# Block compression of local keys and values: permuted token order, bias as a fifth row, three products per weight tile in place of six

## What was changed

The 512 tokens of `z` are stored by their offset modulo 16: the 32 tokens of one remainder stand side by side, so that the moving operand of a weight tile is contiguous. A fifth row is put between the key rows and the value rows of `z`; it holds the two biases at the places of the columns that `ck1` and `cv1` read, zeros elsewhere, and is built in `tmp` by a memset and two copies. Each weight tile has three products of 3 x 31 = 93 columns, one of which is the bias's.

```diff
-        z, cbt1 = pair(at, [4, T])
+        z, _ = pair(at, [5, T])
...
-        def pe_bank(c):
-
-            return (pO, pT)[c][:, 1, 0:1]
+        def z_row(q, j):
+
+            return z[q][:, j + j // 2, :].rearrange("p (r n) -> p n r", r=16)
+
+        def by_window(a):
+
+            return a.rearrange("p (n r) -> p n r", r=16)
...
-                ps = out_bank(s.o0)[:, 0:2 * NCMP].rearrange("p (a n) -> p a n", a=2)
-                bs = pe_bank(c)
+                ps = out_bank(s.o0)[:, 0:3 * NCMP].rearrange("p (a n) -> p a n", a=3)
                 for k in range(CL):
                     tau = s.tile(0, k)
                     wh, wl = weights(tau)
-                    rh, rl = (z[q][:, 2 * c:2 * c + 2, k:k + 16 * (NCMP - 1) + 1:16] for q in range(2))
-                    bh, bl = (pe_s[q][:, c * CL + k:c * CL + k + 1] for q in range(2))
+                    at = k % 16 * 32 + k // 16
+                    rh, rl = (z[q][:, 2 * c:2 * c + 3, at:at + NCMP] for q in range(2))
                     f, l = k == 0, k == CL - 1
-                    pe.matmul(bs, wh, bh, start=f, stop=False)
-                    pe.matmul(bs, wh, bl, start=False, stop=False)
-                    pe.matmul(bs, wl, bh, start=False, stop=l)
                     pe.matmul(ps, wh, rh, start=f, stop=False)
                     pe.matmul(ps, wh, rl, start=False, stop=False)
                     mm = pe.matmul(ps, wl, rh, start=False, stop=l)
...
-                hi(PL.r["z"] + j, z[0][:, j, :], src[:, j % 2, :])
-            hi(PL.r["pe"], pe_s[0], pcol("pe", 0, 64))
+                hi(PL.r["z"] + j, z_row(0, j), by_window(src[:, j % 2, :]))
+            hi(PL.r["pe"], z[0][:, 2, :], tmp[:, 3, :])
...
             norm("p2", to=rn)
+            link(dve.memset(tmp[:, 3, :], 0.0))
+            sync()
+            places = tmp[:, 3, :].rearrange("p (r n) -> p r n", r=16)
+            for c in range(2):
+                link(dve.tensor_copy(places[:, :, 30 * c:30 * c + 2], pcol("pe", c * CL, CL).rearrange("p (s r) -> p r s", s=2)))
+            sync()
             for j in range(4):
                 evict(S["kvc"], j, src[:, j % 2, :])
-                lo(PL.r["z"] + j, z[1][:, j, :], src[:, j % 2, :], z[0][:, j, :])
-            lo(PL.r["pe"], pe_s[1], pcol("pe", 0, 64), pe_s[0])
+                lo(PL.r["z"] + j, z_row(1, j), by_window(src[:, j % 2, :]), z_row(0, j))
+            lo(PL.r["pe"], z[1][:, 2, :], tmp[:, 3, :], z[0][:, 2, :])
...
-                link(dve.tensor_scalar(cst[:, c:c + 1], pe_bank(c), 1.0 / WS, None, ALU.mult))
+                at, b = (0, nc2) if c == 0 else (NCMP, NCMP - 1)
+                link(dve.tensor_scalar(cst[:, c:c + 1], ps[:, b:b + 1], 1.0 / WS, None, ALU.mult))
                 sync()
-                dve.tensor_scalar(tmp[:, 0, 0:nc2], ps[:, 0:nc2], 1.0 / WS, cst[:, c:c + 1], ALU.mult,
+                dve.tensor_scalar(tmp[:, 0, 0:nc2], ps[:, at:at + nc2], 1.0 / WS, cst[:, c:c + 1], ALU.mult,
                                   ALU.add).then_inc(evicted, 1)
```

More of the change, by code:

```diff
@@ L594, in build_program @@
         lse_cols = sb("lse_cols", [P, NQ, P], F16)
-        ARENA = 20800
+        ARENA = 20864
         arena = sb("arena", [P, ARENA])
@@ L673, in build_program @@
         hid16 = sq[:, 1, 0:3 * HD].bitcast(F16)
-        pe_s = [hid16[:, n * HD:(n + 1) * HD] for n in range(2)]
         hid = [hid16[:, (1 + n) * P:(2 + n) * P].rearrange("p (a b) -> p a b", a=2) for n in range(2)]
```

## The computation

```python
n_cmp = (s - CMP_LEN) // CMP_STRIDE + 1          # (512 - 32) // 16 + 1 = 31
starts = np.arange(n_cmp) * CMP_STRIDE
idx = starts[:, None] + np.arange(CMP_LEN)[None, :]

def compress(z, pe, w1, w2):
    blk = z[:, idx] + pe[:, None, :]
    hdn = jax.nn.gelu(jnp.einsum('bnlgd,lde->bnge', blk, w1))
    return hdn @ w2

kc = compress(k_c, pe_k, w1_k, w2_k)
vc = compress(v_c, pe_v, w1_v, w2_v)
```

## Where the time went without the edit

| what | before |
|---|---|
| median of 3 runs | 2107.4 us (2105.67 to 2107.81) |
| the profiled execution | 2105.47 us, span 2103.7 us |
| TensorE busy | 2032.1 us, 97% of the span |
| VectorE, ScalarE busy | 1186.5 us (56%), 810.0 us (39%) |
| from 1430 to 1437 us of the span | VectorE busy 6.86 of 7.00 us, granted TensorE clock 0.50, DMA share 1.13 |
| from 1425.2 to 1426.2 us, from 1428.2 to 1429.2 us | 17 and 16 matmuls, granted clock 1.00 and 0.50 |

### Profiler output for the unedited kernel

The page is one execution under the profiler, slowest core; times in us unless marked ns, Lnnn a source line. Parts: engine busy times, 40 slices in busy tenths (PEclk is TensorE's granted clock), DMA queues, the critical chain, the costliest instruction groups (busy, mean ns, idle before and its releaser), DMA issues. The chain is left out here.

```text
span 2103.7 us, 27645 instructions
## 1 busy us (share of the span) xinstructions
PE 2032.1 (97%) x10761; PEld 966.9 (46%) x10766; DVE 1186.5 (56%) x2179; ACT 810.0 (39%) x1476; POOL 38.5 (2%) x40
## 2 busy tenths in 40 slices
PE   7989999999999999999999999999999999999997
PEld 3444444444444444444444444447544444444443
DVE  5976744546554337776576623358766636864222
ACT  3447732323223222346343322235377743422220
POOL 2000000000000002000000000000000000000000
PEclk9989999999999999999999999997999999999998
DMA  6300223324333222312233333317100031433311
GB/s 203 111 1 1 61 91 105 98 69 135 106 100 110 91 90 78 113 50 78 63 110 110 100 110 94 107 31 242 41 1 1 25 96 36 147 105 109 106 41 40
DMA packets 52185, 179.19 MB, mean 85 GB/s; under 512 B 5984, under 2 KB 9696, under 8 KB 51680
## 3 DMA queue, kind: packets, MB, share of 16 engines
q1 hardware_dynamic: 52064, 177.51, 27.6%
HBM read 174.34 MB, written 2.10 MB: 84 GB/s over the span
## 5 line engine op out<-in xcount | busy, mean ns | idle before, releaser
L1745 DVE SCALAR_TENSOR_TENSOR w_lo<-w_raw,w_hi 128x1024 f16<-128x1024 f32 x317 | 385.3, 1220 | 166.1 <-ACT w_hi L1401 153.4
L1401 ACT ACTIVATE w_hi<-w_raw 128x1024 f16<-128x1024 f32 x317 | 331.0, 1048 | 271.5 <-PE pS L944 261.9
L942 PE MATMUL pS<-xx,w_hi 128*128 128x512 f16 x928 | 353.4, 381 | 1.4 <-DVE xx L1760 1.4
L944 PE MATMUL pS<-xx,w_lo 128*128 128x512 f16 x928 | 353.4, 381 | 0.0
L943 PE MATMUL pS<-xx,w_hi 128*128 128x512 f16 x928 | 353.3, 381 | 0.0
L942 PE MATMUL pS<-arena,w_hi 128*128 128x512 f16 x918 | 348.4, 380 | 2.1 <-DVE arena L1760 1.4
L944 PE MATMUL pS<-arena,w_lo 128*128 128x512 f16 x918 | 348.4, 380 | 0.0
L943 PE MATMUL pS<-arena,w_hi 128*128 128x512 f16 x918 | 348.4, 380 | 0.0
L1410 ACT ACTIVATE arena<-src 128x512 f16<-128x512 f32 x106 | 66.7, 630 | 321.2 <-DVE src L2396 164.0
L1816 DVE TENSOR_TENSOR tmp<-pS,rs 128x512 f32<-128x512 f32 x98 | 67.5, 689 | 138.0 <-PE pS L944 138.0
L944 PEld LDWEIGHTS pS<-xx,w_lo 128*128 128x128 f16 x928 | 90.9, 98 | 110.3 <-issue 1.6
(11 more groups left out here) (340 smaller groups left out, 2674.1 us busy)
## 6 DMA issues: line engine op xcount, KB each, us to landing
w_raw<-in_w SPq DMA_DIRECT2D x317, 512.0 KB, 3.6
X<-in_x SPq DMA_DIRECT2D x1, 2112.0 KB, 8.3
arena<-in_c SPq DMA_DIRECT2D x2, 1024.0 KB, 8.0
out_t<-X SPq DMA_DIRECT2D x8, 256.0 KB, 2.0
arena<-in_h SPq DMA_DIRECT2D x4, 256.0 KB, 14.6
arena<-in_h SPq DMA_DIRECT2D x2, 512.0 KB, 11.8
arena<-in_c SPq DMA_DIRECT2D x2, 256.0 KB, 2.8
arena<-arena SPq DMA_DIRECT2D x4, 128.0 KB, 2.6
```

Source lines behind the costliest of these rows:

```text
L942: pe.matmul(ps, wh, ah, start=f, stop=False)
L944: mm = pe.matmul(ps, wl, ah, start=False, stop=l)
L1401: act.activation(w_hi[:, u % WR, :], w_raw[:, u % RAW, :], ACT.Copy, scale=WS).then_inc(hi_split, 1)
L1745: dve.scalar_tensor_tensor(out=w_lo[:, u % WR, :], in0=w_raw[:, u % RAW, :], scalar=WS, in1=w_hi[:, u % WR, :], op0=ALU.mult, op1=ALU.subt ...
```

## Timing with the edit

Run time stayed within half a per cent, up by 0.33%.

The changed kernel takes 2113.8 us (median of 7 runs, 2113.19 to 2115.48) against 2107.4 us before (7 runs, 2105.56 to 2108.22): a ratio of 1.0033, with a 95% interval of 1.0024 to 1.0043. It is slower by 6.4 us. The profiled execution took 2114.16 us, with a span of 2112.4 us; the one before lies at the low end of its runs, so that the spans differ by more than the medians do.

A forecast was written before the change was run, and what follows sets the result against it. TensorE bounded the compression stages before, VectorE's order of work after. A gain of 5 us there and perhaps 1 us of half clock, against some 2.5 us for strided passes, left 3 to 6 us: 2102.7 us, range 2098.5 to 2106.5.

The forecast's parts named there:

- 93 dense columns: Compression stages on TensorE: 93 columns side by side should need about 0.04 us at full clock, 0.08 at half.
- The 192 products: Both compression stages on TensorE: the products were to cost 8 to 15 us in place of 27.
- bound by VectorE: Compression stages: VectorE's order of work is the new bound, with weight unit 231 ready near 1444.5 us.
- the memset, the copies and the longer bias part: VectorE ahead of the weight splits: about 0.85 us, and bias low part from 0.22 to 0.69 us; together 1.3 us.
- the stages would end some 5 us earlier: End of the compression stages: last products near 1446 us, 5 us earlier, a gain that should last to the end.
- 1 us of half clock: TensorE ahead of `q2`: a short dense run of products may give back 1 us of half clock.
- the price of the strided passes: Eight passes filling `z`: each grows 0.3 to 0.4 us, some 2.5 us more, about as likely as not.
- TensorE's price for strided columns: About 1.7 ns, applied to the four ScalarE and four VectorE passes with f16 64 bytes apart.
- the strongest way to a slower kernel: Passes filling `z`: 2.2 us instead of 0.69, eight adding 12 us, time about 2113 us; slower had chance 0.05.

## Afterwards

### Why the prediction was wrong

The prediction was 2102.7 us, a gain; measured were 2113.8 us. The main cause of the 6.4 us lost is that the eight passes that fill `z` write f16 elements 64 bytes apart, take 2.4 us instead of 0.63 (ScalarE) and 0.69 us (VectorE), and stand one behind the other ahead of the first compression product. Put alone into the kernel before, the strided order made it 12.9 us slower (2120.2 us against 2107.34); taken out of the changed kernel alone, it left 2101.3 us, 6.0 us faster than before. Each of these two does as many products, of the same sizes, as the kernel that it was made from, on other tokens.

- That 93 dense columns take about 0.04 us at full and 0.08 us at half clock was right: 0.043 and 0.079 us were measured, where 62 columns read 16 apart and one bias column had cost 0.423 us per weight tile, in three products of each. The 192 products took 13.1 us without the waits, and 8 to 15 were forecast.
- That the two stages of compression products would then be bound by VectorE, which splits the last weight units late in its order of work, was right: TensorE waits 7.72 us for low parts of weights inside the stages, and the stages last 20.82 us both with strided and with plain passes.
- That the memset, the copies and the longer bias part would add 1.3 us was right: with plain passes the first product came 1.29 us later after VectorE's first operation.
- That the stages would end some 5 us earlier if the passes cost nothing, that this would last through `q2`, and that 1 us of half clock might come back, was right as a mechanism: with plain passes the stages ended 4.95 us earlier, counted from VectorE's first operation, `q2` took 0.71 us less, and the medians differ by 6.0 us.
- **The step that failed is the price of the strided passes.** The prediction took TensorE's price for strided columns, 1.7 ns, and let each pass grow by 0.3 to 0.4 us, some 2.5 us for all eight, and held even that for only about as likely as not. They grew by about 1.7 to 1.8 us each, and with the passes alone the way from VectorE's first operation to the first product grew by 13.74 us. A price for strided reads on one engine was put on strided writes of two others. Turned round, with dense writes and strided reads, the passes took 1.06 and 1.03 us: 0.34 to 0.43 us more than plain, which is what the prediction had counted, and the kernel 2103.29 us, 4.05 us less than before. The forecast's 2.5 us fits the read of f32 and not the write of f16.
- The prediction did name this as the strongest way to a slower kernel, at 2.2 us a pass and 2113 us, inside the chance of 0.05 that it gave to slower. The lengths were near that, at 2.4 us, and the time was 2113.8 us. The mechanism was seen and the chance was too small; none of the rows that the prediction read shows a write with a step, so that they gave no ground for so low a chance.

### What to carry to other kernels

When data have to be permuted on their way into a buffer, let the write be dense and the read take the step: the same permutation, read as f32 and written as f16, took 1.03 to 1.06 us a pass that way and 2.4 us the other. A layout made for the reader is paid by the writer, and it pays on the path if the passes are a chain between engines that ends in the reader's first operand. A price measured for a strided read need not hold for a strided write: here TensorE's price came near for reads by two other engines, and the writes grew by four to five times as much. Where the trace shows no such write, the range has to hold the case where it is several times dearer.

### What the runs showed of the hardware

A pass of 128x512 from f32 to f16 took, in us:

| write of f16 | read of f32 | ScalarE | VectorE |
|---|---|---|---|
| dense | dense | 0.63 | 0.69 |
| 4 bytes apart | dense | 0.79 | 0.74 |
| 8 bytes apart | dense | 1.35 | 1.31 |
| 16 bytes apart | dense | 2.49 | 2.43 |
| 32 bytes apart | dense | 2.34 | 2.33 |
| 64 bytes apart | dense | 2.4 | 2.4 |
| dense | 64 bytes apart | 1.06 | 1.03 |

With strided writes, both engines come to nearly the same lengths. From 16 bytes on it is about 4.7 ns an element (2.41 us over 512), and at 8 bytes about half of that; more distance costs nothing more. VectorE's low part also read one f16 operand with the same step and took no longer than ScalarE's pass, which read densely, so that the write appears to set the length. The strided reads that were timed by themselves are of f32 and the strided writes of f16, so that no run here tells how much of the difference between them is the width of the element.

The operation behind a strided pass has a longer record too, but that is no time on top. A split of weights that takes 1.22 us on VectorE and 1.04 us on ScalarE took 1.41 and 1.34 us there. On VectorE it starts 0.36 us before the record of the pass ends, in place of 0.08, and ends 1.05 us after it, in place of 1.14; from the start of the pass to the start of what follows the split it was 3.39 us in place of 1.74, which is 1.65 us more.

The Trainium skill, on the page Advanced Engine Details and Errata, section SBUF Cachelines, says that accesses to one 16-byte line run at full speed, that two hits on a line are needed to absorb the latency of the memory, and that another line at each access costs. The levelling off from 16 bytes on agrees with that; two hits do not suffice for these writes, since at 8 bytes the pass took 1.35 us in place of 0.63, and the measurement decides.
